# The merged attention heads: stored as rows, and transposed by the DMA that loads them

## The chip, the cores and the metric

The program runs on the 8 cores of one Trainium2 chip. Each core takes one half (2048 tokens) of one of four sequences; the second half of a sequence needs keys and states from the first half, so every core also reads 2048 earlier tokens (zeros for a first half) and computes what it needs from them. The cores don't exchange anything. The metric is the time on the device in microseconds of the slowest core, lower is better.

## The reference

One decoder layer, cut to what matters here:

```python
h  = rmsnorm(x, g_mix)
z  = h @ w_in                     # q, k, v of all branches and the merge gates
A  = retention_chunkwise(...)     # branch 1, then group norm and a swish gate
for g, (window, dilation) in enumerate(((128, 1), (512, 4), (2048, 16))):
    o_g, lse_g = dilated_window_attention(aq[g], ak[g], av[g], window, dilation)
wts = softmax(stack(lse), axis=0)           # the groups merged by their denominators
o   = einsum('gbsh,gbshd->bshd', wts, stack(o_g))
att_branch = o.reshape(B, S, 512) @ w_att_out
gate_r, gate_a = split(sigmoid(gl + b_gate), 2)
x = x + (gate_r * ret_branch + gate_a * att_branch) @ w_o
x = x + square(relu(rmsnorm(x, g_mlp) @ w_up)) @ w_down
x = x + sigmoid(rmsnorm(x, g_ple) @ w_ple_gate) * (p @ w_ple_proj)
```

The change concerns the way of `o`, 2048 tokens by 512 channels on a core, from the attention to its product with `w_att_out`.

## The kernel before, in words

Each engine has a program of its own, and they meet at semaphores alone. The order on every engine comes from one list: each piece of work is an event with a made-up time (`ev`), and the list sorted by that time (`SEQ`) is walked by all five engine programs, each of which issues its part of an event. So a changed time moves work on several engines, and an engine always runs its part in that order. SP issues most loads and stores, in the same order, and a wait in SP's program holds up all that is behind it. GpSimd issues the loads of the weights.

The stages are: retention, attention in three groups of heads (dilation 16, 4, 1), gates, the MLP, and the last gate. The last attention group (`g == 0`) has one step of 128 earlier tokens and then 16 steps (j = 0 to 15) of 128 own tokens. A step has:

- three projections of 8 matmuls: v (`zv`), q (`zq`), k (`zk`), to `pz`
- for q and k an item each: ScalarE squares for the norm (`sq`, L1188, sb_tB), VectorE multiplies by the rotary tables (`ab`, L1375 and L1377, sb_tA and sb_tB), GpSimd adds (L1653), VectorE scales (L1403, sb_qkf), TensorE transposes (`tr`, L751, to `pt`), and a copy brings it to SBUF: ScalarE's for k (L1208, sb_kst), VectorE's for q (L1394, sb_qT). GpSimd makes the multiplied table (`tb`, L1640, sb_cg) from one that SP loads (sb_tab)
- the scores (`S`, L942 adds the mask, L947), exp on ScalarE (L1228, sb_E), and the product with v (`U`, L967 and L968, to `po`)
- the merge: SP loads the sums of the other two groups (sb_mg), VectorE adds `po` (L1431), takes the reciprocal of the denominators (L1435, sb_rl) and multiplies (`ob`, L1439, sb_ob): the merged heads of 128 tokens as rows
- the way out: TensorE transposes sb_ob into `pt` (`ob_tr`), ScalarE copies it (`ob_cp`, L1213, sb_oTt), SP stores it to DRAM (L1861, scr_o[j]).

`pt` is one PSUM bank that all transposes share in turn; each waits until the copy of the one before has read it. Steps overlap: the scores of a step run beside the projections of later ones.

The gates work on 4 groups of 512 tokens (`tg`), in 32 pieces c of 128 channels. A piece has two gate products (`gz`, 8 matmuls each), ScalarE's sigmoids (`sg`, L1248, sb_gr), the retention product (`rz`, 8 matmuls), the attention product (`bz`, 4 matmuls, reads sb_oTg), two multiplications on VectorE (L1449) and an addition on GpSimd. Each of the products `rz` and `bz` waits until VectorE has read its bank in the piece before. sb_oTg holds one group of 512 tokens; `load_oT(tg)` (L1788) fills it with 4 DMAs of 128 tokens from scr_o. Group 0 is loaded after the store of head step 13; group 1 behind `own_in`, at piece 7, groups 2 and 3 at pieces 15 and 23. Pieces of the output product (`d`), of the next norm and of its transposes run between them; these last are DMA transposes from SBUF to SBUF (`e_dt`, L1877).

Of the kernel before, what the change touches and what calls it, by code (L numbers as in the profile page):

```python
# [14 lines left out]
NT = 16  # L15
# [121 lines left out]
class Att:  # L137


    def __init__(self):  # L140
# [4 lines left out]
        for gi, (g, d) in enumerate(GROUPS):  # L145
            span = 128 * d
            for r in range(d):
                if g == 0:
                    ev += [(at + STEP_PRE + (n + 0.5) * STEP_OWN, "w_part", i) for i, n in enumerate((0, 2, 4, 6, 8, 9, 11, 12))]
                for j in range(-1, TOK // span):  # L150
# [6 lines left out]
                    if own:  # L157
# [13 lines left out]
                        if g == 0:  # L171
                            ev += [(s - (14.0 if j == 0 else 7.5), "mg_in", j), (s + 4.5, "ob", j), (s + 8.4, "ob_tr", j), (s + 8.8, "ob_cp", j)]
# [20 lines left out]
        uses = [w for w in in_time(ev) if w[0] in ("tr", "ob_tr")]  # L193
# [41 lines left out]
ROWS = {7: [("own_in", 0)] + [("x_row", t) for t in range(4)], 9: [("x_row", 4)], 11: [("x_row", 5)], 13: [("x_row", 6)],  # L235
# [43 lines left out]
def pt_users():  # L279

    uses = [w for w in SEQ if w[0] in ("rb_tr", "qk_tr", "tr", "ob_tr") or w[0] == "x_tr"]
    return dict(zip(uses[1:], uses[:-1]))
# [44 lines left out]
class Prog:  # L327
# [43 lines left out]
    def tiles(self):  # L371
# [106 lines left out]
        self.oTt = ring("oTt", [128, 512], BF16, 2)  # L478
# [8 lines left out]
        self.mg = [mg0, mg1]  # L487

# [4 lines left out]
        self.oTg = tile("oTg", [128, 4, 512], BF16)  # L493
# [10 lines left out]
        self.gmlp_b = tile("gmlp_b", [128, D], F32)  # L504
        self.junk = ring("junk", [128, 1024], BF16, 2)
# [36 lines left out]
    def sems(self):  # L542
# [93 lines left out]
        self.m_tr = s("m_tr")  # L636
# [10 lines left out]
        self.g_oT = s("g_oT")  # L647
# [92 lines left out]
def pe_program(k):  # L740
# [55 lines left out]
    for what, i in SEQ:  # L796
# [173 lines left out]
        if what == "ob_tr":  # L970
            pe.wait_ge(k.m_ob, i + 1)
            pe.wait_ge(*pt_copied(k, PT_BEFORE[(what, i)]))
            transposes(k.pt[:], k.ob[i % 2][:], 4).then_inc(k.m_tr, 1)
# [37 lines left out]
        if what == "bz":  # L1011
# [7 lines left out]
            if i % 8 == 0:  # L1019
                pe.wait_ge(k.g_oT, 64 * (tg + 1))  # L1020
            if i >= 1:
                pe.wait_ge(k.g_m2, 2 * i)
            group(k.ps[1][:], [(wao[:, c, c0:c0 + 128], k.oTg[:, c, :]) for c in range(4)]).then_inc(k.g_bz, 1)
# [61 lines left out]
def act_program(k):  # L1085
# [18 lines left out]
    for what, i in SEQ:  # L1104
# [104 lines left out]
        if what == "ob_cp":  # L1209
            act.wait_ge(k.m_tr, i + 1)  # L1210
            if i >= 2:
                act.wait_ge(k.m_out[i % 2], 16 * (i // 2))
            act.copy(out=k.oTt[i % 2][:], in_=k.pt[:, 0:512]).then_inc(k.b_cp, 1)  # L1213
# [36 lines left out]
        if what == "ns":  # L1250
            n = N_D + i
            if i == 0:

                act.wait_ge(k.m_ob, NT)
                act.wait_ge(k.m_out[0], 16 * 8)
                act.wait_ge(k.m_out[1], 16 * 8)
# [26 lines left out]
def dve_program(k):  # L1283
# [32 lines left out]
    for what, i in SEQ:  # L1316
# [115 lines left out]
        if what == "ob":  # L1432
# [4 lines left out]
            if i >= 2:  # L1437
                dve.wait_ge(k.m_tr, i - 1)
# [325 lines left out]
def sp_program(k):  # L1764
# [19 lines left out]
    def load_oT(tg):  # L1784
        if tg >= 1:
            sp.wait_ge(k.g_bz, 16 * tg)
        for i in range(4):
            sp.dma_start(out=k.oTg[:, :, i * 128:(i + 1) * 128],  # L1788
# [197 lines left out]
```

## Time and profile before

| | |
|---|---|
| runs | 1574.75, 1572.09 and 1772.38 us, median 1574.75 |
| profiled execution | 1571.55 us, its slowest core (5) spans 1570.4 us |
| cores, span in us | 1551.4, 1566.8, 1568.7, 1552.0, 1554.7, 1570.4, 1567.8, 1551.7 |
| busy of core 5's span | TensorE 94%, VectorE 44%, ScalarE 42%, GpSimd 49% |
| DMA | 132 MB in 132453 packets, mean 84 GB/s |

The profile is of one execution on the slowest core. A time is in us from the start of the span, an idle time stands in brackets with the operation that ended it, and L942 is line 942 of the kernel. The clock column is the granted TensorE clock as a share of 2.4 GHz. Matmuls overlap the one before them on TensorE; so the start of the next operation says when the engine went on. A row of a stretch (796.00:800.00) has its length, then the busy us of TensorE's matmuls, its weight loads, VectorE, ScalarE and GpSimd, each with its number of operations, and at the end the granted clock, the DMA share and GB/s.

### The profile page before, as it was taken

How to read it: one execution, taken by the hardware profiler on the slowest of the kernel's cores; microseconds unless marked ns; L12 is line 12 of the kernel's file. 1: busy time of each engine (PE TensorE's matmuls, PEld its weight loads, DVE VectorE, ACT ScalarE, POOL GpSimd, SP SyncE). 2: the span in 40 equal slices, each digit the busy share in tenths (PEclk: the TensorE clock that was granted, in tenths of full speed). 3: DMA queues.
4: the chain of work that ended last, by engine and by line, in shares of the span. 5: the costliest groups of instructions: out<-in, count | busy, mean ns of one | idle time of the engine just before them, and what ended most of it. 6: DMA issues, size and time to landing. Idle time of an engine off the chain costs nothing.

```text
span 1570.4 us, 28373 instructions; the slowest of 8 cores (1551.4 to 1570.4 us)
## 1 busy us (share of the span) xinstructions
PE 1473.5 (94%) x8160; PEld 753.5 (48%) x8160; DVE 696.6 (44%) x1172; ACT 660.4 (42%) x2144; POOL 772.1 (49%) x801
## 2 busy tenths in 40 slices
PE   4989999979999899999889999988999999999998
PEld 2445555546666555555434444433444444444443
DVE  3635566636565777777722333320320310411444
ACT  3835555557676666677622222222013012022322
POOL 3736666656666777866521221245125035045444
PEclk9999999989999999999989999999999999999999
DMA  7980111291111722466592214298320331201544
GB/s 182 209 185 24 39 51 52 48 158 52 46 48 47 150 90 74 121 126 134 105 156 81 53 36 87 52 147 137 55 52 3 54 54 15 40 14 20 121 121 116
DMA packets 132453, 131.68 MB, mean 84 GB/s; under 512 B 52432, under 2 KB 111696, under 8 KB 132304
## 3 DMA queue, kind: packets, MB, share of 16 engines
q0 software_dynamic: 45808, 48.93, 20.9%
q1 hardware_dynamic: 86496, 80.94, 18.9%
q8 instruction: 72, 1.18, 0.3%
q14 instruction: 77, 0.63, 0.1%
HBM read 150.19 MB, written 19.14 MB: 108 GB/s over the span
## 4 chain that ended last, share of the span: by engine, by line
PE 77%; DMA 8%; DVE 5%; issue 4%; ACT 3%; POOL 2%; DVEq 0%; SPq 0%; ACTq 0%; POOLq 0%
PE pz L746 45%; PE ps L746 22%; PE pt L751 3%; PE po L746 2%; DMA sb_wb<-w_in 2%; DMA sb_actT<-sb_xnE 2%; DVE sb_tB L1377 1%; ACT sb_tB L1188 1%; DVE sb_qkf L1403 1%; DMA sb_xt<-x_own 1%; DMA sb_rtb<-rtabs 1%; DMA sb_oTg<-scr_o 1%; PE ps L947 1%; POOL sb_kf L1570 1%; PE po L967 1%
## 5 line engine op out<-in xcount | busy, mean ns | idle before, releaser
L746 PE MATMUL pz<-sb_wb,sb_hT_own 128*128 128x512 bf16 x1664 | 392.9, 381 | 0.1
L1542 POOL TENSOR_TENSOR sb_aT<-sb_rl 128x512 bf16<-128x512 f32 x128 | 133.4, 1045 | 245.1 <-ACT sb_rl L1102 245.0
L746 PEld LDWEIGHTS pz<-sb_wb,sb_hT_own 128*128 128x128 bf16 x1664 | 176.6, 113 | 137.3 <-issue 2.6
L746 PE MATMUL pz<-sb_actT,sb_wu 128*128 128x512 bf16 x1024 | 224.1, 381 | 6.6 <-ACT sb_rl L1102 4.6
L746 PE MATMUL ps<-sb_wdn,sb_aT 128*128 128x512 bf16 x1024 | 223.9, 379 | 2.0 <-DVE sb_x_t L1472 2.0
L1102 ACT ACTIVATE sb_rl<-pz 128x512 f32<-128x512 f32 x128 | 76.4, 597 | 320.3 <-PE pz L746 308.4
L1653 POOL TENSOR_TENSOR sb_tA<-sb_tA,sb_tB 128x512 f32<-128x512 f32 x85 | 127.5, 1500 | 101.0 <-DVE sb_tB L1377 98.4
L746 PEld LDWEIGHTS pz<-sb_actT,sb_wu 128*128 128x128 bf16 x1024 | 100.6, 98 | 129.4 <-issue 10.3
L1472 DVE TENSOR_TENSOR sb_x_t<-ps,sb_x_t 128x512 f32<-128x512 f32 x64 | 44.0, 691 | 265.9 <-PE ps L746 265.9
L746 PEld LDWEIGHTS ps<-sb_wdn,sb_aT 128*128 128x128 bf16 x1024 | 100.1, 98 | 123.1 <-issue 2.5
L746 PE MATMUL pz<-sb_wb,sb_hT_pre 128*128 128x512 bf16 x464 | 116.4, 396 | 26.6 <-DVE sb_rtB L1299 12.4
L1188 ACT ACTIVATE sb_tB<-pz 128x128 f32<-128x128 f32 x468 | 123.4, 282 | 41.8 <-PE pz L746 40.2
L746 PE MATMUL pz<-sb_hT_own,sb_Wg 128*128 128x512 bf16 x496 | 115.0, 386 | 2.9 <-ACT sb_gr L1248 2.9
L1248 ACT ACTIVATE sb_gr<-pz,sb_bgT 128x512 f32<-128x512 f32 x64 | 43.7, 687 | 163.4 <-PE pz L746 163.3
L1375 DVE TENSOR_TENSOR sb_tA<-pz,sb_cg 128x512 f32<-128x512 f32 x117 | 80.1, 685 | 47.7 <-ACT sb_tB L1188 46.2
L1188 ACT ACTIVATION_READ_ACCUMULATOR sb_tB<-pz 128x1 f32 x468 | 98.9, 211 | 0.0
L1449 DVE TENSOR_TENSOR sb_m<-ps,sb_gr 128x512 f32<-128x512 f32 x63 | 43.2, 691 | 109.9 <-PE ps L746 101.8
L746 PEld LDWEIGHTS pz<-sb_wb,sb_hT_pre 128*128 128x128 bf16 x464 | 55.1, 128 | 69.5 <-issue 40.2
L746 PEld LDWEIGHTS pz<-sb_hT_own,sb_Wg 128*128 128x128 bf16 x496 | 49.1, 99 | 63.7 <-issue 7.0
L1377 DVE TENSOR_TENSOR sb_tB<-pz,sb_cg 128x512 f32<-128x512 f32 x117 | 79.5, 680 | 0.0
L1298 DVE TENSOR_TENSOR sb_rtA<-pz,sb_rtb 128x512 f32<-128x512 f32 x48 | 33.2, 691 | 94.1 <-PE pz L746 62.4
L751 PE MATMUL pt<-sb_ident,sb_qkf 128*128 128x128 bf16 x468 | 45.2, 219 | 30.4 <-DVE sb_qkf L1403 23.5
(197 smaller groups left out, 2270.1 us busy)
## 6 DMA issues: line engine op xcount, KB each, us to landing
sb_wb<-w_in POOLq DMA_DIRECT2D x15, 1024.0 KB, 20.9
sb_tab<-atabs SPq DMA_DIRECT2D x69, 128.0 KB, 2.7
scr_att<-sb_ut SPq DMA_DIRECT2D x32, 264.0 KB, 2.1
sb_xt<-x_pre SPq DMA_DIRECT2D x16, 512.0 KB, 8.6
sb_xt<-x_own SPq DMA_DIRECT2D x16, 512.0 KB, 4.1
sb_wu<-w_up POOLq DMA_DIRECT2D x8, 1024.0 KB, 12.6
sb_wdn<-w_down POOLq DMA_DIRECT2D x8, 1024.0 KB, 17.0
y<-sb_ot SPq DMA_DIRECT2D x16, 512.0 KB, 3.0
```

Source lines behind the costliest of these rows:

```text
L746: ins = pe.matmul(out, l, r, start=(i == 0), stop=(i == n - 1))
L751: ins = pe.transpose(dst[:, off + b * 128:off + (b + 1) * 128], src[:, b * 128:(b + 1) * 128], k.ident[:])
L1102: act.activation(out=k.rl1[u % 2][:], in_=k.pz[u % 3][:], func=AF.Relu).then_inc(k.e_rl, 1)
L1188: ins = act.activation(out=k.tB[i % 3][:, hs], in_=k.pz[i % 2][:, hs], func=AF.Square, accum_out=k.ss4[i % 3][:, h:h + 1])
L1248: act.activation(out=k.gr[n % 4][:], in_=k.pz[which][:], func=AF.Sigmoid, bias=k.bgT[:, which * 8 + i % 8:which * 8 + i % 8 + 1]).then_inc ...
L1298: dve.tensor_tensor(out=hv(k.rtA[slot][:], 4, 128), in0=hv(z[:], 4, 128), in1=cb, op=ALU.mult)
L1375: dve.tensor_tensor(out=hv(k.tA[i % 3][:], 4, 128), in0=hv(z, 4, 128), in1=k.cg[i % 4][:, 0:128].unsqueeze(1).to_broadcast([128, 4, 128]), ...
L1377: dve.tensor_tensor(out=k.tB[i % 3][:].rearrange("p (h a f) -> p h a f", h=4, a=2), in0=swap_view(z, 4), in1=halves(k.cg[i % 4][:, 128:256 ...
L1449: dve.tensor_tensor(out=(k.m1, k.m2)[which][:], in0=bank[:], in1=k.gr[n % 4][:], op=ALU.mult).then_inc(k.g_m2, 1)
L1472: dve.tensor_tensor(out=xh, in0=quarters(k.ps[hf][:]), in1=xh, op=ALU.add).then_inc(k.e_x, 1)
L1542: pool.tensor_tensor(out=k.aT[:, j, tg * 512:(tg + 1) * 512], in0=k.rl1[u % 2][:], in1=k.rl1[u % 2][:], op=ALU.mult).then_inc(k.e_aT, 1)
L1653: pool.tensor_tensor(out=out[:], in0=k.tA[i % 3][:], in1=k.tB[i % 3][:], op=ALU.add).then_inc(k.b_add, 1)
```

## The change

The merged heads are stored as they are, as rows. `ob_tr` (TensorE), `ob_cp` (ScalarE) and the ring sb_oTt go; the event `ob_st` lets SP store sb_ob itself once VectorE has made it, and VectorE waits, before it writes one of the two sb_ob again, for the store of two steps earlier. `load_oT` becomes a DMA transpose from DRAM, four per group of tokens as before. Group 0 gets a tile of its own (oTg_t, behind the merge tiles) and its load is an event at step 5 of the last head group; it reads what steps 0 to 3 stored. Group 1 is loaded at piece 1 of the gates, ahead of g_mlp; groups 2 and 3 stay where they were. The x rows at piece 7 now wait for piece 7 themselves, as the load that stood before them did. Each group's load has a semaphore of its own.

```diff
@@ class Att
-                            ev += [(s - (14.0 if j == 0 else 7.5), "mg_in", j), (s + 4.5, "ob", j), (s + 8.4, "ob_tr", j), (s + 8.8, "ob_cp", j)]
+                            ev += [(s - (14.0 if j == 0 else 7.5), "mg_in", j), (s + 4.5, "ob", j), (s + 7.6, "ob_st", j)]
+                            if j == 5:
+                                ev += [(s + 8.0, "oT_in", 0)]
@@
-ROWS = {7: [("own_in", 0)] + [("x_row", t) for t in range(4)], 9: [("x_row", 4)], 11: [("x_row", 5)], 13: [("x_row", 6)],
+ROWS = {1: [("own_in", 0)], 7: [("x_row", t) for t in range(4)], 9: [("x_row", 4)], 11: [("x_row", 5)], 13: [("x_row", 6)],
         15: [("x_row", 7), ("oT_in", 2)], 23: [("oT_in", 3), ("x_row", 8), ("x_row", 9), ("x_row", 10), ("x_row", 11)],
@@ tiles
-        self.oTt = ring("oTt", [128, 512], BF16, 2)
...
+        oT_first = tile("oTg_t", [128, 4, 512], BF16)
...
-        self.oTg = tile("oTg", [128, 4, 512], BF16)
+        oT_a = tile("oTg", [128, 4, 512], BF16)
...
+        self.oTg = [oT_first, oT_a, oT_a, oT_a]
@@ TensorE
-        if what == "ob_tr":
-            pe.wait_ge(k.m_ob, i + 1)
-            pe.wait_ge(*pt_copied(k, PT_BEFORE[(what, i)]))
-            transposes(k.pt[:], k.ob[i % 2][:], 4).then_inc(k.m_tr, 1)
...
-                pe.wait_ge(k.g_oT, 64 * (tg + 1))
+                pe.wait_ge(k.g_oT[tg], 64)
@@ ScalarE
-        if what == "ob_cp":
-            act.wait_ge(k.m_tr, i + 1)
-            if i >= 2:
-                act.wait_ge(k.m_out[i % 2], 16 * (i // 2))
-            act.copy(out=k.oTt[i % 2][:], in_=k.pt[:, 0:512]).then_inc(k.b_cp, 1)
@@ VectorE, ob
             if i >= 2:
-                dve.wait_ge(k.m_tr, i - 1)
+                dve.wait_ge(k.m_out[i % 2], 16 * (i // 2))
@@ SP
     def load_oT(tg):
-        if tg >= 1:
+        if tg == 0:
+            for i in range(2):
+                sp.wait_ge(k.m_out[i], 16 * 2)
+        if tg == 1:
+            sp.wait_ge(k.b_cg, ATT.n)
+        if tg >= 2:
             sp.wait_ge(k.g_bz, 16 * tg)
         for i in range(4):
-            sp.dma_start(out=k.oTg[:, :, i * 128:(i + 1) * 128],
-                         in_=k.scr_o[4 * tg + i].rearrange("p (c t) -> p c t", c=4)).then_inc(k.g_oT, 16)
+            sp.dma_start_transpose(out=k.oTg[tg][:, :, i * 128:(i + 1) * 128], in_=k.scr_o[4 * tg + i]).then_inc(k.g_oT[tg], 16)
 
     def load_x(t):
+        if t == 0:
+            sp.wait_ge(k.g_bz, 16)
...
-        if what == "ob_cp":
-            sp.wait_ge(k.b_cp, ATT.copy_no[("ob_tr", i)])
-            sp.dma_start(out=k.scr_o[i], in_=k.oTt[i % 2][:]).then_inc(k.m_out[i % 2], 16)
-            if i == 13:
-                sp.wait_ge(k.b_cg, ATT.n)
-                load_oT(0)
+        if what == "ob_st":
+            sp.wait_ge(k.m_ob, i + 1)
+            sp.dma_start(out=k.scr_o[i], in_=k.ob[i % 2][:]).then_inc(k.m_out[i % 2], 16)
         if what == "own_in":
             for j in range(2):
                 sp.wait_ge(k.m_out[j], 16 * 8)
             sp.wait_ge(k.m_ob, NT)
+            load_oT(1)
             sp.dma_start(out=k.gmlp_b[:], in_=bcast_rows(k.g_mlp, D)).then_inc(k.c_gmlp, 16)
-            load_oT(1)
```

ScalarE, the end of a step of the last head group, before (E is exp, tB the squares, kst the copy of k, vaug v):

```order
796 L1228 ACTIVATE sb_E_191<-ps 128x512 x2
797 L1188 ACTIVATE sb_tB_171,sb_ss_1_55<-pz 128x128 x4
798 L1213 COPY sb_oTt_198<-pt 128x512
799 L1208 COPY sb_kst_185<-pt 128x512
800 L1218 CAST sb_vaug_179<-pz 128x4x128
```

and after:

```order
784 L1221 ACTIVATE sb_E_191<-ps 128x512 x2
785 L1186 ACTIVATE sb_tB_171,sb_ss_1_55<-pz 128x128 x4
786 L1206 COPY sb_kst_185<-pt 128x512
787 L1211 CAST sb_vaug_179<-pz 128x4x128
788 L1193 ACTIVATE sb_ln_1_58<-sb_ss_1_55,sb_epsc 128x4
```

Only the copy sb_oTt has gone; exp, squares and the copy of k keep their order. On TensorE the same holds: the transposes of sb_ob between the scores and the projection of v are gone, and nothing else moves.

SP, behind the store of step 5, as it is with the change (mg is the merge tile, tab the rotary table):

```order
194 L1856 DMA sb_mg_203<-scr_att 128x528
195 L1859 DMA scr_o<-sb_ob_197 128x512
196 L1785 DMA_TRANSPOSE sb_oTg_t<-scr_o 128x4x128 x4
197 L1831 DMA sb_tab_160<-atabs 128x256
198 L1856 DMA sb_mg_200<-scr_att 128x528
199 L1859 DMA scr_o<-sb_ob_196 128x512
```

and a step of that group before, where a load of a merge tile is followed by the table at once and the store comes last:

```order
207 L1833 DMA sb_tab_161<-atabs 128x256
208 L1861 DMA scr_o<-sb_oTt_199 128x512
209 L1858 DMA sb_mg_202<-scr_att 128x528
210 L1833 DMA sb_tab_162<-atabs 128x256
211 L1861 DMA scr_o<-sb_oTt_198 128x512
```

The store now stands right behind the merge tile's load, and ahead of the table at this step also four transposing loads.

## Rows read from the trace of the kernel before

**Rows 1.** the page: busy us (share of the span) and instructions; the chain by engine
```profile
PE 1473.5 (94%) x8160; PEld 753.5 (48%) x8160; DVE 696.6 (44%) x1172; ACT 660.4 (42%) x2144; POOL 772.1 (49%) x801
PE 77%; DMA 8%; DVE 5%; issue 4%; ACT 3%; POOL 2%; DVEq 0%; SPq 0%; ACTq 0%; POOLq 0%
```

**Rows 2.** the chain of waits through the last head group, core 5 (start us, us, what)
```profile
676.30 1.73 PE pz L746 x8
766.12 0.22 PE pt L751 x4
772.35 1.73 PE pz L746 x8
```

**Rows 3.** order of time in one step (start, us, engine, line, operation, [idle before])
```profile
762.66 0.62 ACT L1213 COPY sb_oTt<-pt 128x512 bf16<-128x512 bf16 x1
762.98 0.69 DVE L1375 TENSOR_TENSOR sb_tA<-pz,sb_cg 128x512 f32<-128x512 f32 x1 [1.42 <-ACT sb_tB L1188]
763.43 0.38 PE L751 MATMUL pt<-sb_ident,sb_qkf 128*128 128x128 bf16 x4 [0.50 <-ACT sb_oTt L1213]
765.96 0.72 POOL L1640 TENSOR_TENSOR sb_cg<-sb_tab,sb_qgs 128x256 f32<-128x256 f32 x1
765.99 1.24 DVE L1439 TENSOR_TENSOR sb_ob<-sb_mg,sb_rl 128x512 bf16<-128x512 f32 x1 [0.17 <-DVE sb_rl L1435]
767.15 0.41 DVE L1394 COPY sb_qT<-pt 128x512 bf16<-128x512 bf16 x1
767.90 0.38 PE L942 MATMUL ps<-sb_am,sb_ident 128*128 128x512 bf16 x1
768.66 1.09 ACT L1228 ACTIVATE sb_E<-ps 128x512 bf16<-128x512 f32 x2 [0.45 <-PE ps L947]
769.63 0.28 ACT L1188 ACTIVATE sb_tB<-pz 128x128 f32<-128x128 f32 x1
770.95 0.69 DVE L1375 TENSOR_TENSOR sb_tA<-pz,sb_cg 128x512 f32<-128x512 f32 x1 [1.42 <-ACT sb_tB L1188]
```

**Rows 4.** order of time near 743 us, the shortest way from sb_qT to the scores
```profile
743.24 0.41 DVE L1394 COPY sb_qT<-pt 128x512 bf16<-128x512 bf16 x1
743.90 0.38 PE L942 MATMUL ps<-sb_am,sb_ident 128*128 128x512 bf16 x1
```

**Rows 5.** order of time from the group to the gates; one stretch of 4 us
```profile
782.52 0.69 DVE L1439 TENSOR_TENSOR sb_ob<-sb_mg,sb_rl 128x512 bf16<-128x512 f32 x1 [0.17 <-DVE sb_rl L1435]
...
797.35 0.68 DVE L1449 TENSOR_TENSOR sb_m<-pz,sb_gr 128x512 f32<-128x512 f32 x1
797.64 1.74 PE L746 MATMUL ps<-sb_oTg,sb_wao_t 128*128 128x512 bf16 x4 [2.00 <-DMA sb_oTg<-scr_o]
801.91 1.03 PE L746 MATMUL ps<-sb_oTg,sb_wao_t 128*128 128x512 bf16 x4
796.00:800.00 4.00, 2.36 (x6) 0.89 (x7) 2.20 (x5) 1.09 (x2) 3.30 (x4) 0.72 0.73 98
```

**Rows 6.** waits of TensorE, core 2, 768 to 1000 us: us, times, longest
```profile
PE ps L746 <- DMA sb_oTg<-scr_o: 2.7, 1, 2.7
```

**Rows 7.** SP's third load, its landing, TensorE's read of it; SP's SBUF transposes
```profile
901.16 2.51 SPq L1788 DMA_DIRECT2D sb_oTg<-scr_o  x4
DMA to landing us min/median/max: 3.7/4.0/4.1
910.05 1.03 PE L746 MATMUL ps<-sb_oTg,sb_wao 128*128 128x512 bf16 x4
L1877 SPq DMA_TRANSPOSE sb_actT<-sb_xnE x16: 1217/1218/9609, 865.9 to 1064.3; - x16
DMA to landing us min/median/max: 3.0/3.1/21.7
```

**Rows 8.** the cores (span, mean granted clock)
```profile
core 2: 1568.7 us, clock 0.987
core 5: 1570.4 us, clock 0.988
```

More of the change, by code:

```diff
@@ L191, in __init__ @@
         self.n = n
-        uses = [w for w in in_time(ev) if w[0] in ("tr", "ob_tr")]
+        uses = [w for w in in_time(ev) if w[0] == "tr"]
         self.copy_no = {w: i + 1 for i, w in enumerate(uses)}
@@ L279, in pt_users @@
 def pt_users():
-    uses = [w for w in SEQ if w[0] in ("rb_tr", "qk_tr", "tr", "ob_tr") or w[0] == "x_tr"]
+    uses = [w for w in SEQ if w[0] in ("rb_tr", "qk_tr", "tr") or w[0] == "x_tr"]
     return dict(zip(uses[1:], uses[:-1]))
@@ L635, in sems @@
         self.m_ob = s("m_ob")
-        self.m_tr = s("m_tr")
         self.m_cp = s("m_cp")
@@ L646, in sems @@
         self.w_o_s = s("w_o")
-        self.g_oT = s("g_oT")
+        self.g_oT = [s("g_oT%d" % i) for i in range(4)]
         self.g_gz = s("g_gz")
@@ L1019, in pe_program @@
             if i % 8 == 0:
-                pe.wait_ge(k.g_oT, 64 * (tg + 1))
+                pe.wait_ge(k.g_oT[tg], 64)
             if i >= 1:
                 pe.wait_ge(k.g_m2, 2 * i)
-            group(k.ps[1][:], [(wao[:, c, c0:c0 + 128], k.oTg[:, c, :]) for c in range(4)]).then_inc(k.g_bz, 1)
+            group(k.ps[1][:], [(wao[:, c, c0:c0 + 128], k.oTg[tg][:, c, :]) for c in range(4)]).then_inc(k.g_bz, 1)
         if what == "d":
@@ L1252, in act_program @@
             if i == 0:
-                act.wait_ge(k.m_ob, NT)
-                act.wait_ge(k.m_out[0], 16 * 8)
-                act.wait_ge(k.m_out[1], 16 * 8)
+                act.wait_ge(k.b_cp, ATT.n)
+                act.wait_ge(k.b_ut, 6 * NT)
             act.wait_ge(k.d_new, 2 * i + 2)
```

## The prediction

> **What bounds the kernel now.** I read the page first: TensorE is busy for 94% of the span and makes up 77% of the chain that ended last [rows 1]. So a microsecond counts only where TensorE loses it. The stages that the change touches are the last head group (about 664 to 785 us on core 5) and the gates behind it.
>
> Then the chain of waits through the last head group. It repeats every step, from the projection at 676.30 to the one twelve steps later at 772.35: 96.05 us, 8.00 us a step [rows 2]. The same step in order of time [rows 3] shows how it hangs together. TensorE's transpose of k at 763.43 stood idle before, for 0.50 us, until ScalarE's copy sb_oTt (762.66, the transposed merged head) had freed the PSUM bank. The four transposes of sb_ob hold TensorE 0.22 us, as every such four do in the chain [rows 2]. A reader would take both for gain: 0.72 us, a step of 7.28.
>
> But a **second loop** runs through the same step, and it holds no sb_oTt [rows 3, 4]. Scores begin at 767.90; exp starts 0.76 us later (768.66), ScalarE's squares 0.97 after that (769.63), VectorE's product sb_tA 1.32 after that (770.95). From such a product (762.98) VectorE works on, never idle for more than 0.17 us, to the copy sb_qT (767.15): 4.17 us. And sb_qT releases the next scores. How soon? Here 0.75 us lie between the two starts; at 743.24 and 743.90 it was 0.66, the shortest in the group. So the second loop is 0.76 + 0.97 + 1.32 + 4.17 + 0.66 = 7.88 us. Part of the 4.17 is the multiplication sb_ob: 1.24 us beside GpSimd's product of 765.96, but 0.69 us at 782.52, where GpSimd rests [rows 3, 5].
>
> At the edge to the gates TensorE waits 2.00 us for the first load of sb_oTg, at 797.64 [rows 5]; core 2 waited 2.7 us [rows 6]. TensorE had idled a good deal there, and the clock granted from 796 to 800 was 0.72 on average, a mixture of its two levels (2.4 and 1.2 GHz).
>
> **The change, part by part.**
> - *16 transposes leave TensorE, 16 copies leave ScalarE.* The first loop falls to 7.28 us; the second, 7.88, now sets the step. 14 steps by 0.12 gain 1.7 us. Bounds: 0 (the usual 0.75 to 0.8 is what sb_qT really needs) and 14 by 0.72, 10.1 us. I take 1.7, because the second loop is made of rows that the edit does not touch. Behind the group three transposes lie on TensorE's own path (ahead of the first gate, of the last head's product, and in the gates): 0.22 each.
> - *Stores straight from sb_ob.* They go out right behind a load that waits for the same multiplication, so SP waits no more than before. New is that this multiplication waits for the store of two heads earlier. That one goes out some 16 us before, and stores landed after 3.8 us at the median: nothing, as long as landing stays under 14 us. sb_qT and the scores stand behind that wait, so a miss would cost at once.
> - *First load during the group.* SP issues four transposing DMAs where it now issues the table of 711.67. Such a DMA takes 1.22 us of issue [rows 7], so the table goes out some 5.4 us later and lands near 722 instead of 716; GpSimd multiplies it at 723.53. It fits by one microsecond, and GpSimd's next addition has some 2.8 us of slack before VectorE wants it. If traffic stretches the issues, one step starts late: I take 0, bounds 0 and 3 us. The wait of 2.00 us goes. Next late is VectorE. Its product of 797.35 can start at 797.13, after one transpose less; the second follows 0.62 later, lasts 0.69, and TensorE's matmul of 801.91 [rows 5] waits for it: 797.13 + 0.62 + 0.69 + 0.2 = 798.6, that is 3.3 us earlier at the full clock. At the half clock TensorE's own two groups (0.87 and 1.73 us, doubled) end at 800.6: 1.3 us. I take 2.6 of these bounds, as part of the half-clock time follows the wait that goes. On core 2 the same sum gives 2.3. One of the three transposes is inside this term.
> - *Second load early, g_mlp behind it.* Before, it was issued at 839.50 and nobody waited. Nothing, hidden under forty microseconds of gates.
> - *Third and fourth load by transposing DMA.* Here the trace has no row of the thing itself, a transpose that reads DRAM. The third load went out at 901.16 (four issues in 2.51 us, landing after 3.7 to 4.1) and TensorE read it at 910.05 [rows 7]. At 1.22 us and small gaps the last of four now starts at 905.0. SBUF transposes of twice the size landed after 3.1 us, the plain load from DRAM after 4.1: 908.1 to 909.1. It fits by one to two microseconds; the fourth (960.46, read at 972.21) by four. Bounds: 0 us (no gain, since nobody waits now) and the third rival's sum. I take 0, by the nearest row, the SBUF transposes.
>
> The Trainium skill (VectorE: DVE Perf Modes, section The three transpose paths) puts a 128x128 transpose at 1309 ns by DMA and 390 ns on TensorE, and advises TensorE where PSUM will do. By it a load of 16 blocks takes 20.9 us, and the kernel would end some 16 us above the time before, an estimate from that page. This trace speaks against it: eight blocks landed in 3.1 us, under 0.4 us a block [rows 7].
>
> **The sum.** Core 5: 1.7 + 0.22 + 2.6 + 0.22 = 4.7 us, from 1570.4 to 1565.7. Core 2: 1.7 + 0.22 + 2.3 + 0.22 = 4.4, from 1568.7 to 1564.3 [rows 8]. Core 5 stays the slowest. Against the profiled execution, 1571.55 us, that is 1566.8. That execution was 0.5 us below the fastest run shown and 3.2 below their median, 1574.75; with the runs at 1572.09 and 1574.75, mean 1573.4, I say **1568.7 us**.
>
> **The rivals.**
> 1. *The second loop loosens too.* If TensorE, running ahead, moves GpSimd's product off sb_ob (1.24 to 0.69), that loop is 7.33, and 7.28 is the floor: 7.7 to 10.1 us from the group and 3.0 behind it, 1560 to 1563. For it: 0.69 stands in the rows. Against it: GpSimd's addition starts right behind sb_tB and its product right behind that, both tied to VectorE's own beat, not to TensorE. Chance 0.13.
> 2. *Nothing that counts moves.* sb_qT really needs its 0.75, and TensorE waits for VectorE or for gate weights where it waited for the load. 0 to 2 us: 1571 to 1573. For it: the first loop is only 0.12 longer than the second. Against it: the 0.66 exists. Chance 0.13.
> 3. *Slower: transposing loads run one after another.* At T us each, the third load makes TensorE wait 4T - 8.9 and the fourth 4T - 11.75. Together they eat the gain of 4.7 from T = 3.2. At T = 3.1, each waiting for the landing before it, 1572.9; at T = 5, 19.4 us of waits and 1588. For it: one transpose landed after 21.7 us under heavy traffic, and no row shows one from DRAM. Against it: quiet queues at 901, and 1.22 us between issues. Chance 0.10. The skill's figure above is this mechanism.
>
> The forecast has 0.62; 0.02 is left for what I don't see.
>
> **How the numbers follow.** 1558 to 1576 holds the forecast with its bounds (1565 to 1572), a half-clock stretch more or less, the first two rivals and the mild end of the third: 0.8 and a little. Two per cent, about what a measurement of this kernel can tell from no change, are 31 us. Only a T above some 7 us reaches that: slower 0.04, faster 0.02, within 0.94.
>
> **What would show it.** Right: steps of 7.85 to 7.9 us in the group, TensorE's wait there put down to sb_qT and none to a copy on ScalarE; no wait for sb_oTg at its first read and one under 1 us for VectorE behind it; transposing loads landing after 3 to 4 us and no wait at the third and fourth. Wrong: steps near 7.3 with sb_ob at 0.69, or still at 8.00; landings above 5 us, or TensorE waiting for sb_oTg in the gates.

## The result, and the profile after

The changed kernel takes **1568.46 us** (median of 7 runs), against 1574.75 before (median of 7). The ratio of the two is **0.9961, 95% interval 0.9948 to 0.9975**: 6.1 us, with 4 to 8 possible. The prediction said 1568.7 us from a sum of 4.7 us. So the size of the gain came out nearly right; its make-up did not, as the rows below show. The profiled execution took 1567.83 us. One of the seven runs before and two of the seven after took 180 to 220 us longer, at a lower granted clock on one half of the cores, and the ratio leaves them out.

The page of the changed kernel (its slowest core, 1; busy time of each engine, and the chain's shares) answers to [rows 1]:

```profile
PE 1472.0 (94%) x8096; PEld 749.7 (48%) x8096; DVE 694.8 (44%) x1172; ACT 652.3 (42%) x2128; POOL 772.4 (49%) x801
PE 79%; DMA 6%; DVE 5%; issue 4%; ACT 2%; POOL 1%; DVEq 0%; ACTq 0%; SPq 0%; POOLq 0%
```

Two lines of its table of cores (span, mean granted clock) answer to [rows 8]:

```profile
core 1: 1566.8 us, clock 0.989
core 5: 1564.8 us, clock 0.987
```

TensorE bounds the kernel as before. Core 5 fell from 1570.4 to 1564.8 us and is no longer the slowest. No core is the slowest for good: the last head group starts between 652 and 674 us from core to core and from execution to execution, in all kernels here. The spans of single cores therefore say little to 5 us. What repeats to 0.1 us, where no late load comes between, are the distances within a core, and the rest of this text argues from them.

**Distances on all eight cores.** "Scores" is the time from the start of the first scores of the last head group to that of the last (15 steps); "to the gates" from the first scores to the first product with sb_oTg; "gates, first part" from there to that product's last use of the first load; "rest of the gates" from there to the last such product. Lowest to highest of eight cores, in brackets the median.

| kernel | scores | to the gates | gates, first part | rest of the gates | ratio to before |
|---|---|---|---|---|---|
| before | 119.2 to 119.3 | 130.8 to 133.1 (132.0) | 39.7, core 5: 41.4 | 186.4 to 186.5 | |
| changed | 116.3 to 119.2 | 126.6 to 129.4 (128.0) | 40.2 | 186.4 to 186.5 | 0.9961 |

The gain is in the first two columns; 0.5 us comes back in the third, and the third and fourth load changed nothing in the last. Core by core it is uneven. Core 5 gained 1.4 us in the scores, 5.7 up to the end of the first part of the gates. Core 2 gained nothing in the scores and 2.4 in all.

**The step.** One step of the changed kernel on core 1, in order of time (start, length, engine, line, operation, idle before); it answers to [rows 3, 4]. L944 is the mask's matmul ahead of the scores, as L942 was:

```profile
742.05 1.23 DVE L1431 TENSOR_TENSOR sb_ob<-sb_mg,sb_rl 128x512 bf16<-128x512 f32 x1 [0.17 <-DVE sb_rl L1427]
743.20 0.41 DVE L1386 COPY sb_qT<-pt 128x512 bf16<-128x512 bf16 x1
743.86 0.38 PE L944 MATMUL ps<-sb_am,sb_ident 128*128 128x512 bf16 x1 [0.49 <-DVE sb_qT L1386]
744.61 1.08 ACT L1221 ACTIVATE sb_E<-ps 128x512 bf16<-128x512 f32 x2 [1.36 <-PE ps L949]
745.58 0.29 ACT L1186 ACTIVATE sb_tB<-pz 128x128 f32<-128x128 f32 x1
746.90 0.69 DVE L1367 TENSOR_TENSOR sb_tA<-pz,sb_cg 128x512 f32<-128x512 f32 x1 [1.49 <-ACT sb_tB L1186]
749.91 1.24 DVE L1431 TENSOR_TENSOR sb_ob<-sb_mg,sb_rl 128x512 bf16<-128x512 f32 x1 [0.17 <-DVE sb_rl L1427]
751.07 0.41 DVE L1386 COPY sb_qT<-pt 128x512 bf16<-128x512 bf16 x1
751.74 0.38 PE L944 MATMUL ps<-sb_am,sb_ident 128*128 128x512 bf16 x1 [0.58 <-DVE sb_qT L1386]
```

From scores to scores 751.74 - 743.86 = 7.88 us. The links are 0.75, 0.97, 1.32, 4.17 and 0.67, those of the second loop as it stood in the rows of before: it sets the step now. TensorE's waits in the group (us in total, times, longest; core 1, 672 to 782 us) say the same: the wait is now for sb_qT. In the kernel before the same stretch had 13 waits for ScalarE's copy sb_oTt, 6.5 us in all. One wait of 0.4 us for ScalarE's other copy, sb_kst, stood there before and has stayed.

```profile
PE ps L944 <- DVE sb_qT L1386: 5.8, 11, 0.7
PE pt L753 <- DVE sb_qkf L1395: 1.7, 1, 1.7
PE pt L753 <- ACT sb_kst L1206: 0.4, 1, 0.4
```

The first two steps of the group took 7.27 and 7.26 us, where the kernel before had 7.3 and 8.0. GpSimd's product and sb_ob in the second of them and in the next, same core:

```profile
678.51 0.69 DVE L1431 TENSOR_TENSOR sb_ob<-sb_mg,sb_rl 128x512 bf16<-128x512 f32 x1
678.54 1.24 POOL L1632 TENSOR_TENSOR sb_cg<-sb_tab,sb_qgs 128x256 f32<-128x256 f32 x1
...
685.80 0.72 POOL L1632 TENSOR_TENSOR sb_cg<-sb_tab,sb_qgs 128x256 f32<-128x256 f32 x1
685.83 1.24 DVE L1431 TENSOR_TENSOR sb_ob<-sb_mg,sb_rl 128x512 bf16<-128x512 f32 x1 [0.17 <-DVE sb_rl L1427]
```

At 678 VectorE starts 0.03 us first: it takes 0.69 and GpSimd's product 1.24 instead of 0.72. At 685 GpSimd is first by as little, and VectorE pays the half microsecond, in this step and in nearly all later ones. So the second loop is 7.88 - 0.55 = 7.33 us long while VectorE comes first, and 7.88 afterwards. In the first two steps TensorE did not wait for sb_qT at all. Before, sb_ob took 0.69 us in the second step too (core 1, at 676.93), and the step was 7.98 all the same: there the other loop, over ScalarE's copy, held it.

**The late table.** The second of the waits above is new. The first load and what followed it, same core, in order of time:

```profile
711.71 6.10 SPq L1785 DMA_TRANSPOSE sb_oTg_t<-scr_o  x4
717.92 0.50 SPq L1831 DMA_DIRECT2D sb_tab<-atabs  x1
725.18 0.69 DVE L1431 TENSOR_TENSOR sb_ob<-sb_mg,sb_rl 128x512 bf16<-128x512 f32 x1 [0.17 <-DVE sb_rl L1427]
727.51 0.72 POOL L1632 TENSOR_TENSOR sb_cg<-sb_tab,sb_kgs 128x256 f32<-128x256 f32 x1 [4.82 <-DVE sb_tB L1369]
730.93 0.38 PE L753 MATMUL pt<-sb_ident,sb_qkf 128*128 128x128 bf16 x4 [1.70 <-DVE sb_qkf L1395]
```

The landing of that table, and of the four transposing DMAs ahead of it:

```profile
DMA to landing us min/median/max: 9.4/9.4/9.4
DMA to landing us min/median/max: 5.4/8.0/10.7
```

The table went out at 717.92, landed after 9.4 us, and GpSimd stood idle for 4.82, until 727.51, 0.2 us after that landing. (The row names VectorE's sb_tB; on six other cores the same wait is put down to the table.) With GpSimd idle sb_ob took 0.69 instead of 1.24, so that step was short (7.33 us), and the next was long: 9.53. Together they are 16.86 against two of 7.87: 1.1 us lost on core 1. GpSimd waited 2.6 to 5.0 us for this table on every core. On core 2 the long step was 10.8, on cores 5 and 6 9.4 and 9.1, on core 7 8.2; cores 0, 3 and 4 had only the short one.

Core 2's step is the longest because of the clock. TensorE waited there only 0.2 us longer than on core 1 (1.87 against 1.70), but behind that wait half the clock was granted for over 3 us (columns as in [rows 5]):

```profile
731.40:734.60 3.20, 3.20 (x12) 1.15 (x10) 2.75 (x6) 1.25 (x4) 3.17 (x4) 0.50 1.17 220
```

**The edge and the later loads.** TensorE's second product with the first load, in order of time, answers to [rows 5]; the third load and TensorE's read of it, under it, to [rows 7]:

```profile
796.53 1.02 PE L748 MATMUL ps<-sb_oTg_t,sb_wao_t 128*128 128x512 bf16 x4 [0.55 <-DVE sb_m L1441]
...
895.55 5.84 SPq L1785 DMA_TRANSPOSE sb_oTg<-scr_o  x4
904.45 0.81 PE L748 MATMUL ps<-sb_oTg,sb_wao 128*128 128x512 bf16 x3
```

The landing of the third load:

```profile
DMA to landing us min/median/max: 2.7/4.0/5.1
```

No core waits for sb_oTg any more; all eight wait 0.5 us for VectorE instead, which is the half microsecond that comes back. From the last scores of the group to this second product core 5 took 18.0 us before and takes 13.9; core 2 15.7 and 13.5. Two stretches of core 5 before, with the clock near the end of the row, say where its extra comes from:

```profile
784.20:794.20 10.00, 7.11 (x24) 2.83 (x23) 0.00 (x0) 3.74 (x5) 0.00 (x0) 0.50 1.19 188
797.90:801.10 3.20, 3.20 (x9) 1.21 (x8) 0.83 (x2) 0.00 (x0) 2.29 (x4) 0.50 0.99 106
```

Core 5 had half the clock for some 10 us ahead of the first product and for over 3 behind it; now it has it for some 7 us ahead and none behind. Core 2 had some 7 us ahead and none behind, both times. The stretch ahead began at 784, before the wait for the load, and ones of 10 us stand on cores 3, 4 and 7 of the changed kernel; so a part of core 5's gain belongs to the execution and not to the change.

The third load's last transpose was issued at 900.2, landed 2.7 us later at 902.9, and TensorE read it at 904.45: 1.6 us to spare, and 1.5 to 2.2 on all cores. The fourth had 4 us here and over 5 on the others.

### The profile page after: what moved, and what is told of

It is laid out like the page before. It is cut to its first block, busy times and chain, and to the rows that moved or that the text cites. A ratio compares the mean times of both kernels' runs of the same rounds, so it can differ in the third digit from the quotient of the medians.

```text
span 1566.8 us, 28168 instructions; the slowest of 8 cores (1545.5 to 1566.8 us)
## 1 busy us (share of the span) xinstructions
PE 1472.0 (94%) x8096; PEld 749.7 (48%) x8096; DVE 694.8 (44%) x1172; ACT 652.3 (42%) x2128; POOL 772.4 (49%) x801
## 4 chain that ended last, share of the span: by engine, by line
PE 79%; DMA 6%; DVE 5%; issue 4%; ACT 2%; POOL 1%; DVEq 0%; ACTq 0%; SPq 0%; POOLq 0%
PE pz L748 47%; PE ps L748 22%; PE pt L753 3%; PE po L748 2%; DMA sb_wb<-w_in 2%; DMA sb_rtb<-rtabs 2%; DMA sb_actT<-sb_xnE 2%; DVE sb_tB L1369 1%; DVE sb_qkf L1395 1%; PE ps L949 1%; ACT sb_tB L1186 1%; PE ps L944 1%; POOL sb_kf L1562 1%; DVE sb_tA L1367 1%; PE po L969 0%
## 5 line engine op out<-in xcount | busy, mean ns | idle before, releaser
L748 PEld LDWEIGHTS pz<-sb_actT,sb_wu 128*128 128x128 bf16 x1024 | 100.7, 98 | 129.6 <-issue 10.9
L1464 DVE TENSOR_TENSOR sb_x_own_rows<-ps,sb_x_own_rows 128x512 f32<-128x512 f32 x64 | 44.2, 691 | 58.9 <-PE ps L748 58.9
## 6 DMA issues: line engine op xcount, KB each, us to landing
sb_tab<-atabs SPq DMA_DIRECT2D x69, 128.0 KB, 2.6
```

The lines of the kernel that those rows point to most:

```text
L748: ins = pe.matmul(out, l, r, start=(i == 0), stop=(i == n - 1))
L1464: dve.tensor_tensor(out=xh, in0=quarters(k.ps[hf][:]), in1=xh, op=ALU.add).then_inc(k.e_x, 1)
```

## The experiments

Ten kernels, all but the ninth timed beside the kernel before on the same chip. They were not timed beside the changed kernel, so that two of them are compared by their ratios. Distances in the tables as above, from one profiled execution each; ratios are to the kernel before, with their 95% intervals.

### 1 and 2: sb_ob behind sb_qT, in the changed kernel and in the one before

```diff
-(s + 4.5, "ob", j)
+(s + (5.75 if j < 15 else 4.5), "ob", j)
```

> The changed kernel, with VectorE's reciprocal and multiplication (sb_rl, sb_ob) moved behind the copy sb_qT in 15 of 16 steps of the last head group; TensorE's order is the same. Theory (two loops): the loop over ScalarE's copy is gone, and the one that is left runs through sb_ob and sb_qT; TensorE waits for sb_qT 0.5 us a step. With sb_ob out of that loop the step falls from 7.87 to what TensorE itself has to do, 7.3 us, the wait for sb_qT goes, 13 steps by 0.53 and up to 1 us at the last: 1561 to 1562 us against 1568.5, about 8 per mille under the kernel before. Rival (VectorE itself, or ScalarE's queue, holds the step): the multiplication then stands ahead of sb_tA, which comes later by as much, so the step stays at 7.7 to 7.9 and the time at 1567 to 1569.

> The kernel before, with the same move of sb_rl and sb_ob behind sb_qT in 15 steps. Theory (two loops): here ScalarE's copy sb_oTt sets the step, TensorE waits for it 0.5 us a step and never for sb_qT. So the step stays at 8.00 (7.95 to 8.05), the wait for sb_oTt stays at 0.5 each, and the time is that of the kernel before within 1 us, 1 to 2 us less at most at the group's end. Rival (one loop only, the one through sb_ob and sb_qT, of which the wait for sb_oTt is a shadow): the step falls here as well, to 7.3 to 7.5, and the time by 6 to 8 us.

| kernel | steps | scores | ratio to before |
|---|---|---|---|
| changed, sb_ob behind sb_qT | 7.1 to 7.3, but three of 9.3 to 11.1, one or two of 7.5 to 8.8, the last 7.8 | 116.6 to 118.5 | 0.9955 (0.9930 to 0.9979) |
| before, sb_ob behind sb_qT | 8.0 to 8.1, but the first 7.1 or 7.2, one of 9.3 to 9.5, the last 7.3 or 7.4 | 119.8 to 120.0 | 1.0013 (0.9986 to 1.004) |

TensorE's waits in the kernel before with this edit (core 0, 682 to 785 us):

```profile
PE pt L751 <- ACT sb_oTt L1213: 6.5, 13, 0.5
PE pt L751 <- DVE sb_qkf L1403: 1.2, 1, 1.2
```

The same edit does two things. Where ScalarE's copy is there the step stays at 8.00 and TensorE waits for that copy as before; where it is gone most steps fall to 7.1 to 7.3. So there are two loops, and either holds the step while the other is cut. That settles the question the prediction turned on. But the 7 us expected of the first kernel didn't come: long steps took them. The first of them, on core 5, in order of time, GpSimd beside VectorE:

```profile
673.27 0.88 POOL L1497 DMA_DIRECT2D sb_Wg<-w_in  x1
674.18 0.74 POOL L1632 TENSOR_TENSOR sb_cg<-sb_tab,sb_kgs 128x256 f32<-128x256 f32 x1
674.50 2.87 DVE L1395 TENSOR_TENSOR sb_qkf<-sb_tA,sb_rs 128x512 bf16<-128x512 f32 x1
674.87 1.26 POOL L1645 TENSOR_TENSOR sb_tA<-sb_tA,sb_tB 128x512 f32<-128x512 f32 x1
676.10 0.71 POOL L1632 TENSOR_TENSOR sb_cg<-sb_tab,sb_qgs 128x256 f32<-128x256 f32 x1
677.62 0.38 PE L753 MATMUL pt<-sb_ident,sb_qkf 128*128 128x128 bf16 x4 [2.20 <-DVE sb_qkf L1395]
```

sb_qkf, 0.68 us otherwise, starts while GpSimd's product runs. It ends at 677.37, 0.56 us after the last of three GpSimd instructions that follow each other without a gap (676.10 + 0.71 = 676.81). That row of three came about because GpSimd's issue of a weight load (0.88 us) had pushed the product right up to the addition. The Trainium skill (SBUF — State Buffer, section SBUF: two separate sides) says that VectorE, with two inputs in SBUF, and GpSimd, when it reads SBUF, share a pair of ports, that whoever starts first keeps it for the whole instruction and that the other blocks. The trace agrees, here and in sb_ob's 1.24 us beside GpSimd's product against 0.69 alone; in this row the block lasted over three instructions.

### 3: GpSimd's weight issues moved into its gap

On top of experiment 1:

```diff
-ev += [(at + STEP_PRE + (n + 0.5) * STEP_OWN, "w_part", i) ...]
+ev += [(at + STEP_PRE + (n + 0.17) * STEP_OWN, "w_part", i) ...]
```

> The changed kernel with sb_rl and sb_ob behind sb_qT, as in the last such kernel, and one thing more: GpSimd's issues of the gate weight loads (Wg, wro_t, wao_t) go out behind its product for q, ahead of the addition it waits 1.9 us for, instead of behind that addition. Theory (GpSimd's queue and the operands in SBUF that both engines read): in the kernel without this, the issue (0.9 us) pushed GpSimd's product, addition and product together without a gap, VectorE's sb_qkf started inside that row and took 2.9 us instead of 0.68, and TensorE waited 2.2; four steps took 9.3 to 11 us. With the issue in the gap no sb_qkf takes over 1.5 us, the steps are 7.1 to 7.3, and the first to the last scores of the group take 109 us (110 to 112 with a late table behind the first load) instead of 117 to 118: 1559 to 1562 us, 0.990 to 0.992 of the kernel before. Rival (the traffic of the weight loads slows the step, wherever they are issued): the four long steps stay, 1567 to 1569.

Ratio 0.9956 (0.9936 to 0.9975) where 0.990 to 0.992 was expected, scores 111.8 to 119.4. The long steps are gone, all but one: thirteen of 15 steps take 7.1 to 7.3, on all cores (the last takes 7.8 to 8.0), with the same weights loaded, and no sb_qkf took over 1.0 us. So it was the place of the issue and not the loads' traffic. The one that is left is the step behind the first load, and it has grown: 10.9 to 18.4 us. On core 3 GpSimd waited 13.1 us for the table. The faster step had moved first load, weight load and table onto each other. My 110 to 112 us held for one core and was 0.3 to 7.4 short on the others: what the short steps gave, the late table took.

### 4, 5 and 6: where the first load stands

In the changed kernel: behind the table instead of ahead of it (4); behind the store of head row 11 instead of 5, where no table follows (5); at its old late place (6).

```diff
-ev += [(s + 8.0, "oT_in", 0)]          # j == 5
+ev += [(s + 8.7, "oT_in", 0)]          # 4
-if j == 5:
+if j == 11:                            # 5
+if j == 13:                            # 6, and load_oT(0) waits for GpSimd's last product
```

> The changed kernel, with the first load's four transposing DMAs behind the table's load on SP instead of ahead of it (one event moved from 8.0 to 8.7). Theory: in the changed kernel the four issues took 6.1 us and the table behind them landed 9.4 us after its issue, so GpSimd's product stood idle 4.8 us, TensorE's transpose of k 1.7, and two steps took 16.85 instead of 15.74 us on core 1 (18.1 on core 2). With the table first, those two steps take 15.7 to 15.8 on all cores, GpSimd waits for no table there, and the kernel ends 1.1 to 2.4 us sooner: 1566 to 1567.5. Rival (traffic of the weight loads, not the place in the queue, delays the table): GpSimd still waits 2 us or more for a table in that stretch and nothing is gained.

> The changed kernel with one change: its first load six heads later (behind the store of head row 11). Theory: no table stands behind the four issues, so the step that took 9.5 to 10.8 us on cores 1, 2, 5, 6 takes 7.9, and the first to the last scores take 116.8 to 116.9 us on all cores, as in the kernel whose first load came late; the edge to the gates stays as in the changed kernel, without a wait for the load. 1566 to 1568 us, up to 1 per mille under the changed kernel. Rival (another wait for a load or table in its place): some cores again show a step over 9 us, or a wait for sb_oTg_t; nothing gained.

> The changed kernel, with its first load put back to where the kernel before has it, behind the store of head row 13 and GpSimd's last product, but still four transposing DMAs. It splits the gain at the edge to the gates. Theory: TensorE waits for sb_oTg at the first product again, not 2.0 but 2.0 plus 2.5 us of longer issue plus 1 of longer landing, 4.5 to 6 us; the stall of the late table (1.1 us) is gone; the time is 1570 to 1573, so that nearly all of the measured gain sits in the early load, less the steps' 1.7 us. Rival (the early load is worth nothing, other waits would take its place): 1567 to 1569, as the changed kernel.

| kernel | scores | to the gates | TensorE's wait for the load | ratio to before |
|---|---|---|---|---|
| 4, behind the table | 116.8 to 117.4, core 1: 120.7 | 126.5 to 131.4 (127.0) | none | 0.9966 (0.9937 to 0.9995) |
| 5, at row 11 | 116.9 | 126.5 to 128.3 (127.5) | none | 0.9968 (0.9956 to 0.9980) |
| 6, late | 116.8 to 116.9 | 129.7 to 136.8 (132.5) | 3.0 to 9.4 | 0.9979 (0.9957 to 1.0000) |

Kernel 4 met its rival on one core (on three others GpSimd waited 0.6 to 1.5 us for a table, on four not at all): the issues on core 1, and under them the waits of GpSimd and VectorE there from 725 to 760 us:

```profile
717.74 9.71 SPq L1785 DMA_TRANSPOSE sb_oTg_t<-scr_o  x4
```

```profile
POOL sb_cg L1632 <- DMA sb_tab<-atabs: 7.1, 1, 7.1
DVE sb_mg L1423 <- DMA sb_mg<-scr_att: 3.6, 1, 3.6
```

There the four issues took 9.71 us, and the merge sums and the next table behind them came late. So moving the load by one place only changed who was late. Kernel 5, with the load where little is queued behind it, has the same clean group on all eight cores. In time neither can be told from the changed kernel. By the distances the late table is worth from 0.6 us gained (116.3 against 116.9, by the short step) to 2.3 lost (119.2), and on average of the cores 0.4 lost; a ratio that is good to 1 per mille can't show that. One execution is no bound for it, though: kernel 9 below has the same head group as the changed kernel, and on its core 5 the table came later still:

```profile
729.60 0.71 POOL L1632 TENSOR_TENSOR sb_cg<-sb_tab,sb_kgs 128x256 f32<-128x256 f32 x1 [6.54 <-DMA sb_tab<-atabs]
```

That step took 13.35 us, half the clock was granted behind it, and the scores took 121.9 us, 5.0 lost.

Kernel 6 shows what the end of transposes and copies brings by itself: 119.2 to 116.9, 2.3 us, on all cores alike. Its ratio is that of 3.3 us gained (0 to 7), though nearly all of the gain was expected to sit in the early load. It also shows what the early load hides: 4.6 to 5.6 us of waiting on six cores, near the 4.5 to 6 expected, and 3.0 and 9.4 on the other two. TensorE's wait at the first product on core 1:

```profile
PE ps L748 <- DMA sb_oTg_t<-scr_o: 5.4, 1, 5.4
```

### 7: the early load alone, in the kernel before

```diff
+oT_first = tile("oTg_t", [128, 4, 512], BF16)   # oTg[0]
-if i == 13:
-    sp.wait_ge(k.b_cg, ATT.n)
+if i == 11:
+    ...                                         # wait for the stores of rows 0 to 3
     load_oT(0)
```

> The kernel before with one part of the change: its first load of the merged heads, plain as it was, goes into a tile of its own during the last head group (behind the store of head row 11). Transposes on TensorE and copies on ScalarE stay. Theory (the gain has two parts that add): the step of 8.00 us and the 119.2 us from the first to the last scores stay on all cores; TensorE's wait of 2.0 to 2.7 us for sb_oTg goes, another of 0.5 us for VectorE stands in its place, and the kernel takes 2 to 3 us less, 0.998 to 0.9985 of the kernel before. Rival (the load's wait covered another one of the same length): TensorE waits 2 us for VectorE, ScalarE or GpSimd at the same product, and nothing is gained.

0.9978 (0.9966 to 0.9990). Scores 119.1 to 119.2: the steps did not move. To the gates 129.2 to 130.0 (129.4), 2.6 us less than before; in the first part of the gates 0.7 us came back (40.4). TensorE waits 0.5 us for VectorE at the second product, as in the changed kernel. The two parts of the gain exist apart from each other: 2.3 us by the steps, 2.6 less 0.7 by the load. The changed kernel takes 40.20 us for that first part and this one 40.42: the 0.22 between them is the one group of four transposes that left this stretch.

### 8: plain loads

`dma_start_transpose` in `load_oT` becomes the plain `dma_start` of the same 128 tokens; the transposition of the merged heads is left out.

> The changed kernel with its 16 transposing loads as plain ones of the same size, which leaves the transposition of the merged heads out. Theory (the table was late because four transposing DMAs take 6.1 us to issue with a weight load under way): four plain ones take 2.5 to 3.5 us, the table of that step lands in time, no step is over 8.1 us, and the first to the last scores take 116.3 to 116.9 us on all cores; 1566 to 1567.5 us, 1 to 2 us under the changed kernel, and so the whole price of transposing by DMA. Rival (any four loads ahead of a table make it late, since the data path is busy with the weights): steps of 9 to 11 us on some cores as in the changed kernel, the same time.

0.9940 (0.9921 to 0.9959), scores 116.3 to 117.3, no step over 8.3 us. The first load on core 5, where the four issues took half as long as with transposing:

```profile
710.51 3.07 SPq L1785 DMA_DIRECT2D sb_oTg_t<-scr_o  x4
```

GpSimd still waited for the table, 0.5 to 2.9 us on cores 0, 1, 4, 5 and 7, but TensorE waited no more than 0.4 us for what GpSimd makes. The table issued behind the four loads landed after 7.9 to 10.0 us on cores 1, 2 and 5, behind the transposing ones after 8.8 to 9.5; in experiment 5, with the same weight loads and no load ahead, no table there took over 6.9. So with four loads ahead, plain or not, the table was slower, and with three more microseconds of issue it came too late for TensorE. How much the weights' traffic adds is not shown: no run has the load ahead of a table without them. The two ratios, 0.9940 and 0.9961, overlap in their intervals, so the price of transposing by DMA is not measured in time; by the scores it is from 0.6 us gained (core 3, 116.3 against 116.9) to 2.3 lost (core 2, 119.2 against 116.9), on average 0.6 lost.

### 9: the third load's transposes one after another

```diff
 for i in range(4):
+    if tg == 2 and i >= 1:
+        sp.wait_ge(k.g_oT[tg], 16 * i)
```

> The changed kernel, where the third load's four transposing DMAs are made to run one after another: SP waits for the landing of each before it issues the next. This is the third rival of the prediction, by force. Theory (T is landing plus issue, 3 to 4.5 us): TensorE waits 4T - 8.9, 3 to 9 us, for sb_oTg at that load, once on each core, and the execution ends by about as much later, 1571 to 1577. In the changed kernel they were 1.2 to 2.1 us apart, which is why there was no wait. Rival (the transposes were one after another anyway, only their issue ran ahead): no wait or under 1 us.

One execution, 1576.54 us. TensorE waited 3.4 to 4.8 us for that load on every core. SP and TensorE on core 5 in order of time, and then a stretch behind the wait (its length, busy us of TensorE, its weight loads, VectorE, ScalarE, GpSimd; clock, DMA share, GB/s):

```profile
900.30 11.96 SPq L1787 DMA_TRANSPOSE sb_oTg<-scr_o  x4
913.92 1.87 PE L748 MATMUL ps<-sb_oTg,sb_wao 128*128 128x512 bf16 x4 [4.56 <-DMA sb_oTg<-scr_o]
```

```profile
915.00:920.00 5.00, 5.00 (x13) 1.72 (x12) 1.36 (x2) 0.00 (x0) 2.00 (x3) 0.53 0.00 0
```

The last landed at 913.7, so T is 13.4 / 4 = 3.35 us, and 4T - 8.9 = 4.5, the wait that came. The third rival's sum gives the wait, and T would have been above its break-even of 3.2. It did not come about because the transposes overlap: 1.2 to 2.1 us from one issue to the next. And a wait costs more than its length: the rest of the gates took 191.4 to 194.2 us instead of 186.5, 4.9 to 7.7 for waits of 3.4 to 4.8. The granted clock behind the wait was 0.53, nearly half speed, for 5 us. So the rival's sum, which adds up waits alone, was too small for its cost.

### 10: what beats both kernels

Experiments 1, 3 and 5 together: sb_ob behind sb_qT, GpSimd's weight issues in its gap, the first load at row 11.

> The kernel with sb_ob behind sb_qT and GpSimd's weight issues in its gap, and the first load of sb_oTg_t moved six heads later (behind the store of head row 11 instead of 5), where no table is issued behind it any more and the last weight load is out. Theory: no product of GpSimd waits for a table; the first to the last scores take 108 to 109 us on all eight cores, the load lands before the gates' first product, which waits for VectorE 0.5 us as in the changed kernel. 1558 to 1561 us, 0.989 to 0.991 of the kernel before. Rival: issued so late it is not there, and TensorE waits 1 to 3 us for sb_oTg_t at the edge to the gates: 1560 to 1563.

**1557.42 us (median of 5), ratio 0.9901, 95% interval 0.9886 to 0.9915.** Steps of 7.1 to 7.3 and a last one of 7.8 on six cores, and one more of 7.5 or 7.6 on the other two; scores 108.0 to 108.5; to the gates 117.6 to 118.8. TensorE's wait for VectorE's copies on the slowest core (4, 680 to 790 us), and then the weight load in the gap and what stands beside sb_qkf now:

```profile
PE ps L944 <- DVE sb_qT L1386: 0.9, 1, 0.9
```

```profile
692.59 0.68 DVE L1395 TENSOR_TENSOR sb_qkf<-sb_tA,sb_rs 128x512 bf16<-128x512 f32 x1
692.82 1.59 POOL L1645 TENSOR_TENSOR sb_tA<-sb_tA,sb_tB 128x512 f32<-128x512 f32 x1 [0.71 <-DVE sb_tB L1369]
695.03 0.88 POOL L1497 DMA_DIRECT2D sb_Wg<-w_in  x1
697.00 1.57 POOL L1645 TENSOR_TENSOR sb_tA<-sb_tA,sb_tB 128x512 f32<-128x512 f32 x1 [1.08 <-DVE sb_tB L1369]
```

TensorE waits for sb_qT once, at the last step, and sb_qkf starts 0.23 us ahead of GpSimd's addition instead of inside its product. In the other steps it waits for nothing at the scores: the step is now TensorE's own work. GpSimd still waited up to 1.9 us for a table on six cores, against the expectation; the two longer steps stand where it did, and TensorE shows nothing else of it. The first edit alone, the first two together and the third alone all came out with the changed kernel's time. The first uncovered the long steps, and the second the late table; only with that gone do the short steps count.

## Why the prediction was right or wrong

- **TensorE bounds the kernel, and the second loop sets the step at 7.88.** Confirmed: 7.88 by the same five links, the wait put down to sb_qT, and experiments 1 and 2 show both loops.
- **14 steps by 0.12 = 1.7 us.** Mis-sized: 2.3 us (experiments 5 and 6, 116.9 against 119.2). The steady steps did gain 0.12. The second step gained 0.7: sb_ob comes ahead of GpSimd's product there, the second loop is 7.33 and no limit, and with the copy gone TensorE takes 7.26. I had taken one length for that loop, and the row of 1.24, without looking at the first steps.
- **Rival 1, sb_ob at 0.69 and steps of 7.3.** Not in the steady steps, so the forecast stood. But it is real: in the first steps, and in the one step on most cores where GpSimd waited for the table. I had argued that GpSimd's beat hangs on VectorE's and not on TensorE's; 0.03 us decide who comes first. Experiments 1 and 10 take sb_ob out of the loop and show steps of 7.1 to 7.3.
- **The three transposes of 0.22.** They are gone. The one in the gates can be read off: 40.42 us with it (experiment 7), 40.20 without. The other two could not be told apart in the rows.
- **Stores straight from sb_ob cost nothing.** Confirmed: no wait for a store in any of the rows; they landed after 4.7 us at the median and 9.9 at most on core 1, 10.3 on any core, under the 14 named.
- **The first load makes the table late: cost 0, bounds 0 and 3.** The value did not hold: 0.6 gained on three cores and 0.2 on a fourth, 0.7 to 2.3 lost on the others. Nor did the bound of 3 in experiment 9's execution, where core 5 lost 5.0. I reckoned with 1.22 us an issue, from issues in quiet stretches, and with the table landing 4 us later. With a 1 MB weight load under way it was 1.5 us an issue and 9.4 us. The clock had no term here, and on core 2 it made the step 1.1 us longer than core 1's beyond what TensorE waited. I had named the traffic as the danger and still took the quiet price.
- **The wait of 2.00 goes, VectorE is next with under 1 us: 2.6 us on core 5, 2.3 on core 2.** The mechanism is confirmed: no wait for the load, 0.55 us for VectorE. To the second product core 2 gained 15.7 - 13.5 = 2.2, as said. Core 5 gained 18.0 - 13.9 = 4.1: it had half the clock for some 13 us around the wait before and for 7 now. The 10 us ahead had ended before the wait began, so only the 3 behind can have come of it; for the rest the term had no row.
- **Third and fourth load: transposing DMA, landing after 3 to 4 us, one to two and four microseconds to spare.** The margins were 1.6 and 4 us, no wait, as said. The landing was 2.7 to 5.1 at the third, 5.2 at the median of twelve, and 8.0 for the first load. "Landings above 5 us" was my sign for a wrong step: it appeared, and meant nothing, as a landing counts against its reader, not against a number.
- **The Trainium skill's 1309 ns per 128x128 transpose** (VectorE: DVE Perf Modes, section The three transpose paths) would have made a load of 16 blocks 20.9 us, by an estimate from it, and the kernel slower. It took from 895.55 to 902.9, 7.3 us for 16 blocks, under 0.5 us a block; even in single file, 0.84. The trace disagrees with it, as [rows 7] did.
- **Core 5 stays the slowest.** Wrong: core 1, by 2 us. Which core is slowest changes with the start of the group, and one profile can't tell it.
- **1568.7 us, 4.7 us gained.** 1568.46, and 6.1 (4 to 8). That the time agrees to 0.2 us is luck: I started from 1573.4, the mean of two runs, where the median was 1574.75, and took 1.4 us too little off. The profiled executions gained, up to the end of the first part of the gates, 5.7 us on core 5 (predicted 4.7, of which 0.2 behind it) and 2.4 on core 2 (predicted 4.4). So the total lies nearer to the prediction than its terms do: core 5's edge was too small, the steps' 1.7 too, and the table too cheap. What is between these and the measured 6.1 is within the measurement's width; I have no row for it.

## What to carry to other kernels

When a profile shows an engine waiting for X, follow the same step once more without X: if a second closed loop of waits is nearly as long, removing X gives only the difference, and the next edit belongs into that second loop. Put a bulk of DMA issues where nothing that is needed soon stands behind it in the same queue, and price them with the traffic of that stretch. A step that an edit shortens moves all fixed-place issues against each other, so look at every step of every core again, not at the mean.

## What the runs showed of the hardware

- A VectorE instruction with two inputs in SBUF that starts inside a gapless row of GpSimd instructions ended only behind the whole row: 2.83 to 2.92 us instead of 0.68, three times on core 5 (experiment 1). Where it could start in a gap of 0.7 us, 0.23 ahead of GpSimd's next instruction, it took 0.68 (experiment 10).
- A DMA transpose of 128x512 bf16 from DRAM took 1.17 to 1.3 us to issue in quiet stretches, up to 4.4 us with a weight load under way (experiment 4, core 1) and up to 6.2 in the changed kernel's second load (core 2). It landed after 2.5 us at the earliest and after 13.6 to 17.9 in experiment 6, on core 1, beside weight loads; the plain loads of the kernel before, at the same place on core 5, took 10.7 to 16.1. Four of them overlap in one queue.
- Waits of 3.4 to 4.8 us of TensorE inside a busy stretch cost 4.9 to 7.7 (experiment 9); the granted clock from 915 to 920, behind the one on core 5, was 0.53.
